# Start addresses of the buffers that TensorE reads, in a two-block transformer kernel

## The chip, the cores and the metric

One core of a Trainium2 chip runs the whole kernel in one launch. The metric is the device time in microseconds (us). A run's time is that of the one core; the kernel before was timed in three runs, and its trace comes from one profiled execution.

## The reference

The reference is two blocks of one layer each, on 512 tokens of width 1024 in float32. Cut to what matters here:

```
# first block: attention + convolution, modulated by c
u = rms_norm(x) * (1 + scale) + shift
p = u @ w_in                                   # q, k, v, gates, conv inputs
attn = attend(rope(q), [k_ctx, rope(k)], [v_ctx, v]) * silu(za)
conv = silu(layer_norm(depthwise31(a * sigmoid(g)))) @ w_pw + b_pw
x = x + gate * (concat([attn, conv * silu(zc)]) @ w_out)
# second block: delta-rule scan (12 heads) + attention over 256 memory tokens
proj = rms_norm(x) @ rw_in
mix = delta_rule_scan(r, decay, k, v, a, b), normed, + bonus, * gate
x = x + concat([mix, memory_attention(q_mem)]) @ w_out_2
x = x + square(relu(rms_norm(x) @ w_ff1)) @ w_ff2      # 1024 -> 4096 -> 1024
```

## The kernel before

**Data.** Activations lie feature-major: 128 partitions by 512 tokens is one tile, and eight tiles are the width. A weight block is 128 by 1024 (512 KB), that is eight 128x128 stationary tiles in a row. SyncE's queue (L731 to L776) loads the blocks in order into the six slots of `ring` (and, at the very start, into nine spare places that `ROOMS` names, L562).

**Split products.** Nearly all large products go through `split_product` (L831 to L844). ScalarE rounds a weight block to a high part (`weights_high`, L1617), VectorE writes what is left as a low part (`weights_low`, L2063), and activations are split likewise. For each of the eight stationary tiles TensorE then issues three 128x512 matmuls in turn:

```
pe.matmul(out, wh, high(k), ...)     # L841
pe.matmul(out, wh, low(k), ...)      # L842
ins = pe.matmul(out, wl, high(k), ...)  # L843
```

so a product is 24 matmuls, and each matmul has a weight load of its own (LDWEIGHTS, which reads the stationary operand of the next matmul while the moving operand of this one streams). Line numbers name the term, tile names tell the stage:

| stage, in order of time | products | moving operand | stationary operand |
|---|---|---|---|
| early and in (0 to 175 us) | 22 | `normed_high`, `normed_low` | `early_*`, `in_weights_*` |
| out (284 to 329 us) | 8 | `gated_high`, `gated_low` | `out_weights_*` |
| pair (336 to 640 us) | 22 | `pair_normed_high`, `normed_low` | `pair_weights_*` |
| mix (688 to 737 us) | 2, then 6 | `mixed_high`, `mixed_low` | `pair_weights_*`, then `weights_*` |
| up, first half (737 to 827 us) | 16 | `normed_high`, `normed_low` | `weights_*` |
| down, first half (827 to 914 us) | 16 | `hidden_high`, `hidden_low` | `weights_*` |
| up, second half (914 to 1004 us) | 16 | as up above | `weights_*` |
| down, second half (1004 to 1091 us) | 16 | as down above | `weights_*` |

The remaining work on TensorE is float32 matmuls: attention's value products (L1062) and transposes (`turn`, L982; `turn_pairs`, L1225), sums through a table of ones or heads (L851), and the 64-wide products of the scan, whose operands all lie in `work`. Attention's scores (L1042 to L1044) are split matmuls too, with `queries_*` and `keys_*`.

**Where the buffers lie.** `sb` (L410) places a buffer behind the one before and rounds its length up to 8 words of 4 bytes. The first one, `ring`, begins at word 4128 (`SBUF_AT`, L80). `region` and `over` place tiles inside `work` or over another buffer at an offset in words. A tile within a buffer lies 2048 bytes behind the one before, and a stationary tile 512 bytes, so every tile of a buffer has the same remainder of its start address by 256 bytes. These remainders follow from the code:

| tile names (buffer they lie in) | remainder before | after |
|---|---|---|
| `ring`, `pair_weights_*` (ring) | 128 | 0 |
| `residual`, `pair_normed_high` (residual) | 128 | 0 |
| `normed`, `normed_low`, `gated_high` (normed) | 128 | 0 |
| `mixed`, `normed_high` (mixed) | 128 | 0 |
| `tables_sb` (identity, ones, heads and others) | 128 | 0 |
| low-rank weights in `small_sb` | 248 | 0 |
| `memory_keys_values`, `head_squares`, `weighted`, `t1_t2`, `silu_cols` | 0 | 0 |
| `weights_*`, `in_weights_*`, `out_weights_*`, `hidden_*`, `mixed_high`, `mixed_low`, the tiles of the scan (work) | 0 | 0 |
| `gated_low` 4, 5 (memory_keys_values) and 6, 7 (work) | 0 | 0 |
| `gated_low` 0 to 3, `early_*`, `queries_*`, `keys_*`, attention's V, the memory input (work, behind `GLU`) | 224 | 0 |
| attention's inverse sums in `small_temps` | 128 | 128 |

Of the kernel before, what the change touches and what calls it, by code (L numbers as in the profile page):

```python
# [46 lines left out]
P = 128  # L47
D = 1024
DK = D // P
S = 512  # L50
# [3 lines left out]
NQ = 4  # L54
CK = 4
TAPS = 31
PAD = (TAPS - 1) // 2
SKEYS = SC + S
# [18 lines left out]
KK_SCALE = 2.0 ** 16  # L77
SIG_MOST = 1e18
RING = 6
SBUF_AT, SBUF_WORDS = 4128, 57344  # L80
QT = S // P
STEPS = NQ * QT
MTILES = S // P
# [30 lines left out]
VEC = [("norm_w", 8), ("b_shift", 8), ("b_scale", 8), ("b_gate", 8), ("qn", 1), ("kn", 1),  # L114
       ("conv_b", 4), ("ln_w", 4), ("ln_b", 4), ("b_pw", 4), ("conv_w", 4 * TAPS), ("mu", 20),
       ("w0", 6), ("a0", 6), ("k_k", 6), ("k_a", 6), ("r_k", 6), ("lnx_g", 6), ("lnx_b", 6),
       ("g_mix", 8), ("g_ffn", 8), ("g_mem", 8), ("mqn", 1), ("mkn", 1), ("cc", 16)]
AT = {}
_n = 0
for _k, _w in VEC:  # L120
    AT[_k] = _n
    _n += _w
NVEC = _n
LORA_AT, G2_AT = NVEC, NVEC + 768
NSMALL = NVEC + 2 * 768
MU_WDAD, MU_GD, MU_PAIR = 0, 1, 2
# [6 lines left out]
_n = 0  # L133
# [270 lines left out]
def build(nc, small, tables, xT, ctxT, memT, weights, saved, outT):  # L404
    plan = psum_plan()
    with ExitStack() as ctx:
        room = [SBUF_AT]
        placed = {}

        def sb(name, *shape):  # L410

            words = int(np.prod(shape[1:]))
            placed[name] = room[0]
            t = nc.alloc_sbuf_tensor_at(name, list(shape), F32, offset=4 * room[0])
            room[0] += -(-words // 8) * 8
            assert room[0] <= SBUF_WORDS
            return t

        def over(name, base, at, *shape):

            return nc.alloc_sbuf_tensor_at(name, list(shape), F32R, offset=4 * (placed[base] + at))
# [10 lines left out]
        KVM = sb("memory_keys_values", P, (2 + MT) * SM)  # L432
        KMEM = KVM[:, 0:2 * SM].rearrange("p (a b) -> p a b", a=2)
        VMEM = KVM[:, 2 * SM:].rearrange("p (a b) -> p a b", a=MT)
        SG = sb("sigmoids", P, 2, S)
        HS = sb("head_squares", P, 2, S)
        HR = sb("head_rstd", P, 2, S)
# [1 line left out]
        QW = sb("weighted", P, S)  # L439
        T12 = sb("t1_t2", P, 2, S)  # L440
        T1, T2 = T12[:, 0, :], T12[:, 1, :]
        MOD = sb("mod_cols", P, 3, DK, 2)
        SMALLT = sb("small_temps", P, 112 + 2 * STEPS)
        SILU = sb("silu_cols", P, DK * GROUP_COLS)
        WORKW = 22656
        work = sb("work", P, WORKW)
        psum = ctx.enter_context(nc.psum_tensor("psum", [P, 8 * S], F32))

        def region(at, *shape):
            n = int(np.prod(shape))  # L450
            v = work[:, at:at + n]
            assert at + n <= WORKW
            if len(shape) == 2:
                return v.rearrange("p (a b) -> p a b", a=shape[0])
            if len(shape) == 3:
                return v.rearrange("p (a b c) -> p a b c", a=shape[0], b=shape[1])
            return v
# [4 lines left out]
        CTX = region(12 * S, DK, SC)  # L462
        PT = region(8 * S, TURNED, SKEYS)
        at = 16 * S
        GLU = region(at, CK, S + 2 * PAD); at += CK * (S + 2 * PAD)
        QD = region(at, NQ, S)
        SQ1 = region(at, DK, S)
        EXTRA_AT = [at, at + 2 * D]
# [7 lines left out]
        ZC = region(at, CK, S); at += CK * S  # L476
        MEM = region(at, DK, SM)
        ZA = region(at, NQ, S); at += NQ * S
        CTS = [region(at, S), region(14456 - S, S)]; at += S
        MODROW = T1  # L480
        CTXSQ = region(16 * S, DK, SC)

        at = 0
# [15 lines left out]
        at = half + 6 * S  # L499
# [22 lines left out]
        BOL = over("bonus_low", "t1_t2", S, P, S)  # L522
        assert sums_at + 2 * S + P <= WORKW

# [2 lines left out]
        MPT = [region(at, HEADS * SM) for at in (inputs + 2 * S, 7 * S)]  # L527
        MPR = [region(at, HEADS * SM) for at in (inputs + 3 * S, inputs + 4 * S, inputs + 6 * S)]

        QHI = over("queries_high", "work", 20600, P, NQ, S)  # L530
        QLO = over("queries_low", "work", 10360, P, NQ, S)
        KH = over("keys_high", "work", 13176, P, SKEYS)
        KL = over("keys_low", "work", 14456, P, SKEYS)
        CATH = over("mixed_high", "work", 0, P, DK, S)
        CATL = over("mixed_low", "work", half, P, DK, S)
        SQ2 = region(inputs, DK, S)
# [12 lines left out]
        WL.append(over("weights_low", "work", 2 * FH_TILES * S + 2 * D, P, 2, D))  # L549
        OUTH = over("gated_high", "normed", 0, P, DK, S)  # L550
        low_at = {4: ("memory_keys_values", 0), 5: ("memory_keys_values", S), 6: ("work", 14 * S), 7: ("work", 15 * S)}
        low_at.update({k: ("work", 20600 + k * S) for k in range(NQ)})
        OUTL = [over(f"gated_low{k}", *low_at[k], P, S) for k in range(DK)]
        FS = region(0, FH_TILES, S)
        FL = over("hidden_low", "work", 0, P, FH_TILES, S)
# [3 lines left out]
        UHX = over("pair_normed_high", "residual", 0, P, DK, S)  # L559
        assert half + DK * S <= 2 * FH_TILES * S and 2 * FH_TILES * S + 4 * D <= WORKW  # L560

        ROOMS = [region(20600 + i * D, D) for i in range(2)] + [region(4 * S + i * D, D) for i in range(2)]  # L562
        ROOMS += [region(14456, D), KVM[:]] + [x[:].rearrange("p a b -> p (a b)") for x in (HS, HR, SG)]

        def room_of(b):

# [31 lines left out]

        NEG = SMALLT[:, 0:12]
        KA1 = SMALLT[:, 12:18]  # L600
        MU1 = SMALLT[:, 18:38]
        SILU_C = SILU[:].rearrange("p (k w) -> p k w", k=DK)
        QN8, MQN8 = SMALLT[:, 38:39], SMALLT[:, 39:40]
        SILU_E = SMALLT[:, 54:70]
        NEGMAX, ROWSUM, ROWINV = (SMALLT[:, 72 + 4 * i:76 + 4 * i] for i in range(3))
        INVERSE = SMALLT[:, 112:112 + 2 * STEPS]
# [117 lines left out]
        def _(sp):  # L724
            ones_at = TAT["ones"][0]
            sp.dma_start(TB[:, ones_at:], tables[:, ones_at:]).then_inc(tables_in, 16)
            sp.dma_start(SV[:, 0:NVEC], small[:, 0:NVEC]).then_inc(small_in, 16)
            for j in range(DK // 2):
                sp.dma_start(X[:, 2 * j:2 * j + 2, :], xT[:, 2 * j:2 * j + 2, :]).then_inc(x_pair_in[j], 16)
            mod_seen = 0  # L730
            for b, name in enumerate(BLOCKS):  # L731
                if name == f"shift{CTX_TILE + 1}":
                    sp.dma_start(CTX, ctxT).then_inc(ctx_in, 16)
                if name == "a3":

                    sp.dma_start(TB[:, 0:ones_at], tables[:, 0:ones_at]).then_inc(token_tables_in, 16)
                    sp.dma_start(SV[:, NVEC:], small[:, NVEC:]).then_inc(low_rank_in, 16)
                if name == "out6":
# [41 lines left out]
        def _(pool):  # L780
            pool.memset(QW[:], 0.0).then_inc(filler_ready, 1)
            pool.memset(SILU[:], 0.0).then_inc(zeroed, 1)
            pool.wait_ge(*is_full("ctx_sum"))
# [743 lines left out]
        def _(act):  # L1527
# [100 lines left out]
            def modulated_high(k):  # L1628
# [3 lines left out]
                act.wait_ge(x_scaled, k + 1)  # L1632
                act.activation(UH[:, k, :], U[:, k, :], ACT.Identity, bias=MOD[:, 0, k, 0:1]).then_inc(u_high, 1)

# [24 lines left out]
            for n, x in enumerate(IN_BLOCKS):  # L1659
# [9 lines left out]
                if x == "g2":  # L1669
                    for k in range(DK):  # L1670
                        act.wait_ge(ctx_scaled, k + 1)
                        ins = act.activation(CTX[:, k, :], CTX[:, k, :], ACT.Identity, bias=MOD[:, 0, k, 1:2])
                    ins.then_inc(ctx_ready, 1)
# [320 lines left out]
        def _(vec):  # L1994
# [56 lines left out]
            def modulation_columns(g, i, bias):  # L2051
                vec.wait_ge(*is_full(f"{g}_t"))
                turned = bank(f"{g}_t", 2 * DK).rearrange("p (k h w) -> p h k w", h=2, w=2)
                out = MOD[:, i].rearrange("p (h k) w -> p h k w", h=2)
                b = cols(bias, 0, DK).rearrange("p (h k) -> p h k", h=2)[:, :, :, None].to_broadcast([P, 2, DK // 2, 2])
# [13 lines left out]
            def modulated_columns(k):  # L2069
# [3 lines left out]
                b = SV[:, AT["b_shift"]:AT["b_shift"] + 2 * DK].rearrange("p (i k) -> p i k", i=2)[:, :, k:k + 1]  # L2073
                free_inc(vec.tensor_tensor(MOD[:, 0:2, k, :], turned, b.to_broadcast([P, 2, 2]), ALU.add), f"mt{k}")
                vec.wait_ge(*is_free(f"mt{k}"))
                link(scaled_product(MOD[:, 1, k, :], MOD[:, 1, k, :], 1.0, col("norm_w", k).to_broadcast([P, 2]), ALU.add))

            def context_scaled(lo, hi):

                vec.wait_ge(rstd, 2)  # L2080
                for k in range(lo, hi):
                    scaled_product(CTX[:, k, :], CTX[:, k, :], MOD[:, 1, k, 1:2], RS[:, 1, 0:SC]).then_inc(ctx_scaled, 1)

# [756 lines left out]
```

## Time and profile before

| | |
|---|---|
| runs | 1093.66 us median of 3 (1092.59 to 1094.22) |
| profiled execution | span 1094.2 us, 22599 instructions |
| TensorE matmul busy | 1056.6 us (97%) |
| TensorE weight load busy | 828.2 us (76%) |
| VectorE busy | 649.6 us (59%) |
| ScalarE busy | 455.0 us (42%) |
| DMA | 94.99 MB, 25.3% of 16 engines' time |

Busy time of matmuls counts overlaps once. The mean length of one matmul in the grouped rows runs from its start until its modelled end, so it is longer than the distance to the next start; that distance is read from two starts in the timeline.

### The profile page before, as it was taken

Reading aid. Unit: us, or ns where it says so; the run is one execution under the profiler, and the core shown is the slowest. Engines: PE = TensorE matmul, PEld = TensorE weight load, DVE = VectorE, ACT = ScalarE, POOL = GpSimd, SP = SyncE. Lnnn points to the kernel's source line nnn. Section 1 sums busy time; section 2 is a strip of 40 time slices with the busy share of each in tenths; the row PEclk is TensorE's granted clock in tenths of the full one; section 3 lists DMA queues with packets and bytes.
Section 4 is the critical chain, followed back from the end, with each engine's and each line's share of the span. In section 5 each row is a group of like instructions: output and inputs, shape, how many; then the busy total and the mean of one; then the engine's idle time right before and its main releaser. Section 6 shows DMA issues by size and latency. Waiting matters only on the chain.

```text
span 1094.2 us, 22599 instructions
## 1 busy us (share of the span) xinstructions
PE 1056.6 (97%) x9830; PEld 828.2 (76%) x9830; DVE 649.6 (59%) x1019; ACT 455.0 (42%) x738; POOL 5.6 (1%) x10
## 2 busy tenths in 40 slices
PE   8999998988999999999999999999999999999998
PEld 6777776776787777777777767787888888888887
DVE  4569898966467665868676757654443223444222
ACT  5344554677325543443535235344442112443111
POOL 0000000000000000000000000000000000000000
PEclk9999999999999999999999999999999999999999
DMA  9812124000522210110110121242233332333330
GB/s 359 357 61 96 58 97 173 1 1 2 192 100 75 76 40 22 41 40 23 40 33 31 41 78 42 70 142 80 94 97 104 98 99 84 96 96 96 97 106 29
DMA packets 26161, 94.99 MB, mean 87 GB/s; under 512 B 2896, under 2 KB 3152, under 8 KB 25552
## 3 DMA queue, kind: packets, MB, share of 16 engines
q1 hardware_dynamic: 26064, 93.54, 25.3%
q8 instruction: 79, 1.29, 0.5%
q14 instruction: 18, 0.15, 0.0%
HBM read 89.34 MB, written 4.19 MB: 85 GB/s over the span
## 4 chain that ended last, share of the span: by engine, by line
PE 77%; DVE 13%; ACT 4%; issue 3%; DMA 2%; SPq 1%; POOL 0%; ACTq 0%; DVEq 0%
PE psum L841 20%; PE psum L843 19%; PE psum L842 19%; DVE work L2007 3%; PE psum L851 3%; DMA ring<-weights 2%; PE psum L1270 2%; PE psum L1257 2%; PE psum L982 1%; PE psum L1026 1%; PE psum L1329 1%; PE psum L1306 1%; DVE small_temps L2194 1%; PE psum L1062 1%; PE psum L1283 1%
## 5 line engine op out<-in xcount | busy, mean ns | idle before, releaser
L2063 DVE TENSOR_TENSOR weights_low<-ring,weights_high 128x1024 fp32r<-128x1024 f32 x70 | 85.8, 1226 | 75.4 <-ACT weights_high L1617 75.4
L1617 ACT ACTIVATE weights_high<-ring 128x1024 fp32r<-128x1024 f32 x70 | 73.7, 1052 | 127.6 <-PE psum L843 127.6
L841 PE MATMUL psum<-normed_high,weights_high 128*128 128x512 f32 x256 | 101.5, 397 | 0.1
L843 PE MATMUL psum<-normed_high,weights_low 128*128 128x512 f32 x256 | 101.1, 395 | 0.0
L842 PE MATMUL psum<-normed_low,weights_high 128*128 128x512 f32 x256 | 101.1, 395 | 0.0
L842 PE MATMUL psum<-hidden_low,weights_high 128*128 128x512 f32 x256 | 99.6, 389 | 0.0
L843 PE MATMUL psum<-hidden_high,weights_low 128*128 128x512 f32 x256 | 99.6, 389 | 0.0
L841 PE MATMUL psum<-hidden_high,weights_high 128*128 128x512 f32 x256 | 99.6, 389 | 0.0
L2007 DVE SCALAR_TENSOR_TENSOR work<-work,small_sb 128x512 f32<-128x512 f32 x116 | 80.1, 747 | 0.1
L1587 ACT ACTIVATE work<-psum 128x384 f32<-128x384 f32 (+1 forms) x116 | 56.9, 540 | 53.3 <-PE psum L982 23.0
L841 PE MATMUL psum<-pair_normed_high,pair_weights_high 128*128 128x512 f32 x176 | 75.5, 429 | 0.8 <-DVE normed_low L2067 0.8
L842 PE MATMUL psum<-normed_low,pair_weights_high 128*128 128x512 f32 x176 | 69.1, 393 | 1.2 <-issue 1.2
L843 PE MATMUL psum<-pair_normed_high,pair_weights_low 128*128 128x512 f32 x176 | 69.0, 392 | 0.0
L1986 ACT ACTIVATE work<-work 128x512 f32<-128x512 f32 x32 | 20.2, 632 | 105.3 <-DVE work L2004 105.3
L841 PE MATMUL psum<-normed_high,in_weights_high 128*128 128x512 f32 x144 | 59.8, 415 | 1.9 <-DVE in_weights_low L2063 1.8
L841 PEld LDWEIGHTS psum<-normed_high,weights_high 128*128 128x128 f32 x256 | 48.1, 188 | 12.1 <-issue 0.8
L842 PEld LDWEIGHTS psum<-normed_low,weights_high 128*128 128x128 f32 x256 | 48.1, 188 | 11.6 <-issue 0.2
L843 PE MATMUL psum<-normed_high,in_weights_low 128*128 128x512 f32 x144 | 56.9, 395 | 0.0
L842 PE MATMUL psum<-normed_low,in_weights_high 128*128 128x512 f32 x144 | 56.8, 395 | 0.0
L843 PEld LDWEIGHTS psum<-normed_high,weights_low 128*128 128x128 f32 x256 | 48.1, 188 | 11.5
L842 PEld LDWEIGHTS psum<-hidden_low,weights_high 128*128 128x128 f32 x256 | 48.0, 188 | 10.1
L841 PEld LDWEIGHTS psum<-hidden_high,weights_high 128*128 128x128 f32 x256 | 48.1, 188 | 10.0
(319 smaller groups left out, 2130.8 us busy)
## 6 DMA issues: line engine op xcount, KB each, us to landing
ring<-weights SPq DMA_DIRECT2D x135, 512.0 KB, 3.6
work<-weights SPq DMA_DIRECT2D x10, 512.0 KB, 13.2
residual<-xT SPq DMA_DIRECT2D x4, 512.0 KB, 6.3
mixed<-weights SPq DMA_DIRECT2D x4, 512.0 KB, 7.7
residual_saved<-residual SPq DMA_DIRECT2D x8, 256.0 KB, 4.4
residual<-residual_saved SPq DMA_DIRECT2D x1, 2048.0 KB, 9.1
outT<-residual SPq DMA_DIRECT2D x8, 256.0 KB, 3.2
tables_sb<-tables SPq DMA_DIRECT2D x1, 1280.0 KB, 13.3
```

The costliest lines, as they stand in the source:

```text
L841: pe.matmul(out, wh, high(k), start=first and n == 0, stop=False)
L842: pe.matmul(out, wh, low(k), start=False, stop=False)
L843: ins = pe.matmul(out, wl, high(k), start=False, stop=last and n == len(order) - 1)
L851: full_inc(pe.matmul(take(name, w), stationary, moving, start=True, stop=True), name)
L982: last = pe.transpose(out[:, t * P:(t + 1) * P], src[:, t * P:(t + 1) * P], tab("ident"))
L1257: ins = pe.matmul(out[rows(q), c, :], NT[rows(1 - q), h, c, :], XN[rows(1 - q), h, c, :], start=True, stop=True)
L1270: ins = pe.matmul(out[rows(q), 0, c, :], Y[rows(q), h, c, :], XT[rows(q), h, c, :], start=True, stop=True)
L1587: free_inc(act.activation(out, bank(name, w) if src is None else src, ACT.Copy), name)
L1617: act.activation(wsplit(q)[0], room_of(b), ACT.Copy).then_inc(w_high, 1)
L1986: act.activation(FS[:, t, :], FS[:, t, :], ACT.Square).then_inc(h_relu, 1)
L2007: return vec.scalar_tensor_tensor(out=out, in0=a, scalar=scalar, in1=b, op0=op, op1=ALU.add)
L2063: vec.tensor_tensor(low, room_of(b), high.bitcast(F32), ALU.subtract).then_inc(w_low, 1)
```

## The change

It moves buffers and changes nothing that is computed, in which order, or on which engine. `SBUF_AT` rises by 32 words. `sb` rounds lengths to `LINE` = 64 words (256 bytes), but for two small buffers that keep 8. The vector columns in `small_sb` are padded from 278 to 320, on the host too, so that the low-rank weights behind them begin on a line; the first load of `small` is 1280 bytes for each partition in place of 1112. In `work` the padded `GLU` moves what lies behind it by 8 words.

```diff
-SBUF_AT, SBUF_WORDS = 4128, 57344
+SBUF_AT, SBUF_WORDS = 4160, 57344
+LINE = 64
...
-NVEC = _n
+NVEC = -(-_n // LINE) * LINE
...
-        def sb(name, *shape):
+        def sb(name, *shape, line=LINE):
...
-            room[0] += -(-words // 8) * 8
+            room[0] += -(-words // line) * line
...
-        MOD = sb("mod_cols", P, 3, DK, 2)
-        SMALLT = sb("small_temps", P, 112 + 2 * STEPS)
         SILU = sb("silu_cols", P, DK * GROUP_COLS)
+        MOD = sb("mod_cols", P, 3, DK, 2, line=8)
+        SMALLT = sb("small_temps", P, 112 + 2 * STEPS, line=8)
...
-        GLU = region(at, CK, S + 2 * PAD); at += CK * (S + 2 * PAD)
+        GLU = region(at, CK, S + 2 * PAD); at += -(-CK * (S + 2 * PAD) // LINE) * LINE
...
-        CTS = [region(at, S), region(14456 - S, S)]; at += S
+        CTS = [region(at, S), region(14464 - S, S)]; at += S
...
-        QHI = over("queries_high", "work", 20600, P, NQ, S)
-        QLO = over("queries_low", "work", 10360, P, NQ, S)
-        KH = over("keys_high", "work", 13176, P, SKEYS)
-        KL = over("keys_low", "work", 14456, P, SKEYS)
+        QHI = over("queries_high", "work", 20608, P, NQ, S)
+        QLO = over("queries_low", "work", 10368, P, NQ, S)
+        KH = over("keys_high", "work", 13184, P, SKEYS)
+        KL = over("keys_low", "work", 14464, P, SKEYS)
...
-        low_at.update({k: ("work", 20600 + k * S) for k in range(NQ)})
+        low_at.update({k: ("work", 20608 + k * S) for k in range(NQ)})
...
-        ROOMS = [region(20600 + i * D, D) for i in range(2)] + [region(4 * S + i * D, D) for i in range(2)]
-        ROOMS += [region(14456, D), KVM[:]] + [x[:].rearrange("p a b -> p (a b)") for x in (HS, HR, SG)]
+        ROOMS = [region(20608 + i * D, D) for i in range(2)] + [region(4 * S + i * D, D) for i in range(2)]
+        ROOMS += [region(14464, D), KVM[:]] + [x[:].rearrange("p a b -> p (a b)") for x in (HS, HR, SG)]
...
-    small = two([vec[k] for k, _ in VEC] + [lora, a["rw_g2_2"][0]], axis=1)
+    vec_words = sum(w for _, w in VEC)
+    small = two([vec[k] for k, _ in VEC] + [np.zeros((P, NVEC - vec_words), np.float32), lora, a["rw_g2_2"][0]], axis=1)
```

## Rows read from the trace of the kernel before

**Rows 1.** The page: busy time, granted clock by slices, chain by engine

```profile
PE 1056.6 (97%) x9830; PEld 828.2 (76%) x9830; DVE 649.6 (59%) x1019; ACT 455.0 (42%) x738; POOL 5.6 (1%) x10
...
PEclk9999999999999999999999999999999999999999
...
PE 77%; DVE 13%; ACT 4%; issue 3%; DMA 2%; SPq 1%; POOL 0%; ACTq 0%; DVEq 0%
```

**Rows 2.** Groups of matmuls by line and tiles: busy us, mean ns, idle us before them

```profile
L842 PE MATMUL psum<-normed_low,weights_high 128*128 128x512 f32 x256 | 101.1, 395 | 0.0
L842 PE MATMUL psum<-hidden_low,weights_high 128*128 128x512 f32 x256 | 99.6, 389 | 0.0
...
L843 PE MATMUL psum<-normed_high,in_weights_low 128*128 128x512 f32 x144 | 56.9, 395 | 0.0
...
L842 PE MATMUL psum<-gated_low,out_weights_high 128*128 128x512 f32 x64 | 25.0, 391 | 0.0
...
L842 PE MATMUL psum<-mixed_low,weights_high 128*128 128x512 f32 x48 | 18.7, 389 | 0.0
...
L843 PE MATMUL psum<-normed_high,early_low 128*128 128x512 f32 x32 | 12.7, 396 | 0.0
```

**Rows 3.** Timeline of TensorE: start and length in us of single matmuls

```profile
914.18 0.40 PE L841 MATMUL psum<-normed_high,weights_high 128*128 128x512 f32 x1
...
1003.78 0.39 PE L841 MATMUL psum<-hidden_high,weights_high 128*128 128x512 f32 x1
...
1085.39 0.39 PE L841 MATMUL psum<-hidden_high,weights_high 128*128 128x512 f32 x1
```

**Rows 4.** The group of the pair stage's second term

```profile
L842 PE MATMUL psum<-normed_low,pair_weights_high 128*128 128x512 f32 x176 | 69.1, 393 | 1.2 <-issue 1.2
```

**Rows 5.** Timeline of TensorE inside a product of the pair stage

```profile
348.27 0.39 PE L842 MATMUL psum<-normed_low,pair_weights_high 128*128 128x512 f32 x1
...
350.54 0.39 PE L843 MATMUL psum<-pair_normed_high,pair_weights_low 128*128 128x512 f32 x1
```

**Rows 6.** Timeline of TensorE in the out stage, fourth product

```profile
302.79 0.39 PE L842 MATMUL psum<-gated_low,out_weights_high 128*128 128x512 f32 x1
303.01 0.39 PE L843 MATMUL psum<-gated_high,out_weights_low 128*128 128x512 f32 x1
303.24 0.39 PE L841 MATMUL psum<-gated_high,out_weights_high 128*128 128x512 f32 x1
303.47 0.40 PE L842 MATMUL psum<-gated_low,out_weights_high 128*128 128x512 f32 x1
303.71 0.39 PE L843 MATMUL psum<-gated_high,out_weights_low 128*128 128x512 f32 x1
```

**Rows 7.** The chain between 65 and 175 us, shares by line

```profile
by line: DVE work L2007 14.3%; PE psum L841 13.9%; PE psum L843 13.6%; PE psum L842 13.6%; issue 6.5%; DVE in_weights_low L2063 4.6%; PE psum L851 3.2%; DVE work L2004 2.9%; DVE t_t L2127 2.6%; PE psum L974 2.5%; DVE work L2137 2.5%; ACT he
```

**Rows 8.** Busy us of each engine late in the in stage

```profile
137.00:172.00 35.00, 33.66 (x144) 26.60 (x144) 34.69 (x53) 18.25 (x28) 0.00 (x0) 1.00 0.29 91
```

**Rows 9.** Groups of 128x128 float32 matmuls and transposes

```profile
L982 PE MATMUL psum<-tables_sb,normed 128*128 128x128 f32 x162 | 24.1, 286 | 2.0 <-ACT work L1587 2.0
L904 PE MATMUL psum<-weighted 128*128 128x128 f32 x62 | 10.6, 333 | 1.3 <-POOL weighted L781 1.3
L982 PE MATMUL psum<-tables_sb,work 128*128 128x128 f32 x62 | 9.6, 283 | 0.8 <-DVE mixed L2470 0.7
L974 PE MATMUL psum<-memory_keys_values,work 128*128 128x128 f32 x32 | 3.7, 275 | 0.0
```

**Rows 10.** DMA's share and GB/s while the first blocks load

```profile
12.00:16.00 4.00, 3.87 (x48) 2.64 (x48) 0.74 (x4) 2.34 (x4) 0.00 (x0) 1.00 1.03 422
...
24.00:28.00 4.00, 2.62 (x40) 2.18 (x40) 1.79 (x2) 1.95 (x3) 0.00 (x0) 1.00 1.03 421
```

**Rows 11.** Two windows; behind POOL stand the granted clock, DMA's share and GB/s

```profile
190.20:193.50 3.30, 3.30 (x24) 2.74 (x23) 3.30 (x6) 1.68 (x4) 0.00 (x0) 0.50 0.17 67
688.60:691.90 3.30, 3.30 (x10) 2.48 (x8) 1.89 (x3) 0.63 (x1) 0.00 (x0) 0.50 0.00 0
```

## The prediction

> **What bounds the kernel now.** I read the page first. TensorE is busy for 1056.6 of 1094.2 us and 77% of the chain that ended last is TensorE's, so the span is mostly the sum of the distances between its matmuls [rows 1]. Only what shortens such a distance, or a wait in front of one, can count. Next came the groups of matmuls with shapes kept apart, because the change can act only through a matmul that takes another time when its operands begin elsewhere. The reader should see that one and the same instruction, a 128x512 split matmul, has two lengths: 389 ns in the down stage, 395 ns in the up stage, 395 and 396 ns in the in stage [rows 2]. The order of the three terms, the sizes and the engine are the same in all of them. The start addresses are not: in the down stage moving and stationary tiles all have remainder 0 by 256; in the up stage the stationary ones have 0 and the moving ones 128.
>
> The length of one matmul is modelled, so I took the distance from the timeline. The 16 up products of the second half, 384 matmuls, run from 914.18 to 1003.78: 89.60 / 384 = 233.3 ns each. The 15 down products behind them, 360 matmuls, run from 1003.78 to 1085.39: 81.61 / 360 = 226.7 ns [rows 3]. The difference is 6.6 ns; the grouped rows gave 6.
>
> Then I looked for a stage that tells "the moving tile is off a multiple of 256" from "moving and stationary tiles have different remainders". The pair stage does: there all operands lie at 128. Inside one of its long products ten distances take 350.54 - 348.27 = 2.27 us, 227 ns each, the down stage's pace [rows 5]. So a remainder of 128 alone costs nothing once the stream has settled; the difference between the two operands does. Its group's mean is nevertheless 393 ns [rows 4]: it is cut into short pieces by other work, and behind each restart some matmuls run slower before the pace settles. The out stage supports the reading within a single product: with tile 6 of `gated_low` (remainder 0, as its weights) the L842 matmul is followed after 303.01 - 302.79 = 0.22 us, and with tile 0 (remainder 224) after 303.71 - 303.47 = 0.24 us [rows 6].
>
> **The change part by part.** The edits have one effect in common: the operands of every split matmul get remainder 0, as in the down stage.
>
> *Up stage.* 3 x 256 = 768 matmuls go from 395 to 389 ns [rows 2]: 768 x 6 = 4.6 us. By the timeline, 6.6 ns on the second half's 384 [rows 3] gives 2.5, twice that 5.1. I take 4.6, with bounds 4.3 and 5.1. It lies wholly on the path: the idle time before these matmuls, the last column, is 0.0 us. What covers it is the making of the next weights (ScalarE and VectorE); the down stage already runs at 226.7 ns with the same two, so nothing becomes late at the new pace.
>
> *Out stage.* 192 matmuls; the L842 group has 391 ns [rows 2], 2 ns over the settled value, and single distances are up to 14 ns over it [rows 6]. 192 x 3 = 0.6 us, less 0.1 for settling behind two restarts: 0.5, bounds 0.3 and 0.7. It is on the path.
>
> *Mix stage.* Six of eight products have equal remainders already (389 ns) [rows 2]. The other two, 48 matmuls, have weights at 128 and moving tiles at 0. At the in stage's 6 ns that is 0.3 us, of which I take 0.15; bounds 0 and 0.3.
>
> *In stage.* 432 matmuls at 395 and 96 early ones at 396 ns [rows 2]: 432 x 6 + 96 x 7 = 3.3 us of TensorE's time. Not all of it can go: the early products come in threes between other work, where, as in the pair stage, the settling remains (4 ns over 389 there [rows 4]). I leave 96 x 7 = 0.7 and 432 x 1 = 0.4 in place; 2.2 remains. And not all of that is on the path: from 65 to 175 us the three lines of split products make 41.1% of the chain, VectorE's convolution taps (L2007) alone 14.3% [rows 7], and from 137 to 172 us VectorE is busy 34.69 of 35 us [rows 8]. A TensorE that is early waits for VectorE there. Queued on TensorE behind a product that waits for `in_weights_low` are the sums over heads and the rotation; VectorE waits for the rotation (L2126), but comes to it only when its own taps are done, so nothing is later than before. 2.2 x 0.41 = 0.9 us; I take 0.8, bounds 0 (VectorE sets the whole stage) and 2.2.
>
> *Pair stage and scores.* The remainders are equal before (all 128, all 224) and equal after, so I cost them at nothing. If it is the distance from 256 that makes the settling slow, the pair stage gains up to 4 ns x 528 = 2.1 us [rows 4]; that is the upper bound, and against it stands that the settled pace at 128 is already 227 [rows 5].
>
> *Float32 matmuls, transposes, the scan.* The scan's operands lie at 0 before and after. The transposes of attention join `tables_sb` (128) with tiles at 128 and at 224 or 0; their groups have 286 and 283 ns [rows 9], 3 ns the wrong way round for a gain by equal remainders, so I take nothing. After the change all meet at 0.
>
> *Loads.* 42 more words for each of 128 partitions are 21.5 KB; at 422 GB/s [rows 10] that is 0.05 us in the queue ahead of x. Blocks that land behind it in spare places at 0 and 224 from 12 to 16 us arrive at 422 GB/s, and those for `ring`, at 128, from 24 to 28 us at 421 [rows 10]. So alignment is worth nothing to a load, and the padding is bounded by 0 and 0.1 us of loss.
>
> The Trainium skill, page "DMA: Bandwidth & Descriptors", section "How a descriptor splits into AXI transactions", would have it otherwise: a transfer that doesn't start on a 256 B boundary pays for the bytes before its start, four beats on 128 for our 4096 B pieces. By that the first loads would be up to 3% quicker, some 0.5 us of their first 16 us, an estimate by that page; the rows above do not show it.
>
> **Sum.** 4.6 + 0.5 + 0.15 + 0.8 - 0.05 = 6.0 us. The profiled execution would go from 1094.2 to 1088.2. Its span is 0.5 us above the median of the three runs, and the difference carries over: 1093.66 - 6.0 = 1087.7 us.
>
> **The rivals.**
>
> *A. Everything TensorE reads at 256 settles at once.* Then the pair stage gains its 2.1 us and the in stage its early part too, 2.2 us at most on the path. 1087.7 - 2.1 - 1.0 = 1084.6. For it: restarts cost something in every stage with a remainder of 128. Against it: the settled pace there is the best one [rows 5].
>
> *B. VectorE sets the in stage.* The 0.8 us stay away: 1088.5. For it: [rows 8]. Against it: 41% of the chain [rows 7].
>
> *C. Addresses have nothing to do with it.* Up and down differ also in which buffers they read and in what else runs. Then 1093.7. Against it: two tiles of the same `gated_low`, with the same weights, differ as their remainders do [rows 6].
>
> The Trainium skill speaks for C. Its page "SBUF — State Buffer", section "Who interferes with whom", says that TensorE never waits on anyone and gives it two read ports of their own, one for each operand; by that rule two operands can't disturb each other wherever they begin, and the sum would be zero. The rows on the out stage speak against it.
>
> *D. Equal remainders hurt short matmuls.* The other side. The only group of 128x128 float32 matmuls that reads both operands from one place at 0 is the filler (L904) with 333 ns, against 286 for transposes with both at 128 [rows 9]. If attention's 224 transposes became 47 ns longer, that is 10.5 us, net 4.5 slower: 1098.2. From (6.0 + 2.2) / 224 = 37 ns on it decides. Against it: L974 reads both operands at 0 from two buffers in 275 ns [rows 9], and the filler is the warm-up at the very start.
>
> *E. Half or less of it.* The pace after has other unsettled stretches than the down stage: 1091.
>
> **What the clock could add.** The granted clock is 2.4 GHz (1.00) but for two windows of about 3.4 us at 1.2 GHz (0.50): from 190.2, early in attention, and from 688.6, at the end of the scan, over the first matmuls of the mix stage [rows 11]. One such stretch more or fewer is worth at most half its length, 1.7 us. The stages that get quicker keep TensorE busy throughout, but everything behind them comes earlier, so a stretch may fall on other work. I expect both to stay.
>
> **How the numbers follow.** Chances: the forecast 0.60 (1087.7, its own range 1086.4 to 1088.8), A 0.13, B 0.12, C 0.06, D 0.02, E 0.07. The range for 8 in 10 holds the forecast and B, takes A in, and adds 1 us for the clock: 1084.5 to 1090.0. A measurement of this kernel tells a difference from none at about 0.2%, 2.2 us, which is 1091.5. Faster: forecast, A, B and most of E, 0.91; same: C and the rest of E, 0.07; slower: D, 0.02.
>
> **What the profile after would show.** The groups of the up stage at 389 ns in all terms, and 384 matmuls of the second half in 87.1 us in place of 89.6. The in stage's and the out stage's groups at 389 to 391. The pair stage's second term still at 392 or 393; at 389 A is right. VectorE's busy time in the in stage unchanged, its end at 172 us earlier by about 1 us; by nothing under B. L982 at 283 to 286. The prediction is wrong if the up stage keeps a distance of more than 229 ns with all operands at 0, or if a stage without split products changes its length.

## The result, and the profile after

The kernel after takes 1088.19 us, the median of four runs (1087.23 to 1089.15), beside 1093.80 us, the median of four, for the kernel before. The ratio is 0.9949, with an interval from 0.9938 to 0.9961: 5.6 us faster, 0.5%. The forecast was 1087.7, with a gain of 6.0. One run of a kernel below (only the moving tiles off) took 1699 us at a mean granted clock of 0.556 and is left out of its comparison.

Two sets of lines of the page after answer to [rows 1]: the busy times, and the shares of the chain.

```profile
PE 1047.9 (96%) x9830; PEld 826.4 (76%) x9830; DVE 649.0 (60%) x1019; ACT 455.2 (42%) x738; POOL 5.6 (1%) x10
...
PE 75%; DVE 15%; ACT 4%; issue 3%; DMA 2%; SPq 1%; POOL 0%; ACTq 0%; DVEq 0%
```

TensorE has the same 9830 matmuls and is busy for 8.7 us less; VectorE and ScalarE are unchanged. TensorE's share of the chain fell from 77 to 75%, and VectorE's rose from 13 to 15%. One place where this shows is the in stage, where VectorE is now more often the last to be ready. This is the chain between 65 and 175 us in after, to be read beside [rows 7]:

```profile
by line: DVE work L2008 19.1%; PE psum L842 10.1%; PE psum L844 9.9%; PE psum L843 9.9%; DVE in_weights_low L2064 6.7%; issue 6.6%; PE psum L975 3.2%; PE psum L852 3.2%; DVE work L2005 2.9%; DVE t_t L2128 2.5%; DVE work L2138 2.5%; ACT head
```

The three lines of split products went from 41.1 to 29.9% there, and the convolution's taps from 14.3 to 19.1%.

The groups of matmuls after that answer to [rows 2] and [rows 4], costliest first (the code's lines are one higher in the kernel after):

```profile
L843 PE MATMUL psum<-normed_low,weights_high 128*128 128x512 f32 x256 | 99.6, 389 | 0.0
...
L843 PE MATMUL psum<-hidden_low,weights_high 128*128 128x512 f32 x256 | 99.6, 389 | 0.0
...
L843 PE MATMUL psum<-normed_low,pair_weights_high 128*128 128x512 f32 x176 | 69.2, 393 | 0.9 <-issue 0.9
...
L844 PE MATMUL psum<-normed_high,in_weights_low 128*128 128x512 f32 x144 | 56.2, 390 | 0.0
...
L843 PE MATMUL psum<-gated_low,out_weights_high 128*128 128x512 f32 x64 | 24.9, 389 | 0.0
...
L843 PE MATMUL psum<-mixed_low,weights_high 128*128 128x512 f32 x48 | 18.7, 389 | 0.0
...
L844 PE MATMUL psum<-normed_high,early_low 128*128 128x512 f32 x32 | 12.5, 390 | 0.0
```

Up, in and out stages have come to the down stage's 389 ns, or within one of it; the mixed product and the pair stage's second term have not moved. The distances themselves, read as in [rows 3], first matmul of the second half's up products, first of its down products, first of its last down product:

```profile
908.91 0.39 PE L842 MATMUL psum<-normed_high,weights_high 128*128 128x512 f32 x1
...
995.95 0.39 PE L842 MATMUL psum<-hidden_high,weights_high 128*128 128x512 f32 x1
...
1077.55 0.39 PE L842 MATMUL psum<-hidden_high,weights_high 128*128 128x512 f32 x1
```

The 384 matmuls of the up stage take 995.95 - 908.91 = 87.04 us, 226.7 ns each in place of 233.3. The 360 behind them take 81.60 us, as before.

**Where the time came from.** I divided both spans at the first matmul of each stage; the in stage ends, and the next begins, at the first of the 32 small products for V in front of the scores (L974, L975 in after). The distances from one such start to the next, in us:

| stage | before | after | gained | forecast |
|---|---|---|---|---|
| in | 152.30 | 150.97 | 1.3 | 0.8 |
| scores' operands and attention | 112.07 | 111.04 | 1.0 | 0 |
| out | 52.23 | 51.63 | 0.6 | 0.5 |
| pair (with the scan's start) | 352.16 | 351.71 | 0.4 | 0 |
| mix | 48.01 | 47.98 | 0.0 | 0.15 |
| up, first half | 90.49 | 88.45 | 2.0 | } 4.6 |
| up, second half | 89.60 | 87.04 | 2.6 | } |
| down, both halves and the end | 177.45 | 177.37 | 0.1 | 0 |

Against these gains, which sum to 8.1, stands 0.25 us by which the in stage starts later: 20.09 against 19.84. In the kernels below it starts between 19.48 and 20.62 (before once more, unchanged, has the 20.62), so this is not shown to be a price of the change. What is left, 7.9, is the difference of the two spans. It is more than the medians' 5.6. The rows show a good half of what is too much: in the profiled execution of before TensorE spends a stretch of attention at half clock [rows 11], and in that of after it doesn't. Two windows of after; behind the five engines stand the granted clock, DMA's share and GB/s:

```profile
188.00:192.00 4.00, 3.66 (x43) 3.18 (x44) 4.00 (x7) 3.12 (x8) 0.00 (x0) 1.00 0.51 210
685.90:689.20 3.30, 3.30 (x9) 2.04 (x7) 1.64 (x3) 0.63 (x1) 0.00 (x0) 0.50 0.00 0
```

### The profile page after: what moved, and what is told of

It reads as the page before. It is cut to its first block, busy times and chain, and to the rows that moved or that the text cites. A ratio compares the mean times of both kernels' runs of the same rounds, so it can differ in the third digit from the quotient of the medians.

```text
span 1086.3 us, 22599 instructions
## 1 busy us (share of the span) xinstructions
PE 1047.9 (96%) x9830; PEld 826.4 (76%) x9830; DVE 649.0 (60%) x1019; ACT 455.2 (42%) x738; POOL 5.6 (1%) x10
## 4 chain that ended last, share of the span: by engine, by line
PE 75%; DVE 15%; ACT 4%; issue 3%; DMA 2%; SPq 1%; POOL 0%; ACTq 0%; DVEq 0%
PE psum L842 19%; PE psum L844 18%; PE psum L843 18%; DVE work L2008 4%; PE psum L852 3%; DMA ring<-weights 2%; PE psum L1271 2%; PE psum L1258 2%; PE psum L1027 1%; DVE small_temps L2195 1%; PE psum L1330 1%; PE psum L983 1%; PE psum L1307 1%; DVE in_weights_low L2064 1%; PE psum L1284 1%
## 5 line engine op out<-in xcount | busy, mean ns | idle before, releaser
L843 PE MATMUL psum<-normed_low,weights_high 128*128 128x512 f32 x256 | 99.6, 389 | 0.0
L843 PE MATMUL psum<-hidden_low,weights_high 128*128 128x512 f32 x256 | 99.6, 389 | 0.0
L843 PE MATMUL psum<-normed_low,pair_weights_high 128*128 128x512 f32 x176 | 69.2, 393 | 0.9 <-issue 0.9
L843 PE MATMUL psum<-normed_low,in_weights_high 128*128 128x512 f32 x144 | 56.1, 390 | 0.0
L843 PEld LDWEIGHTS psum<-normed_low,weights_high 128*128 128x128 f32 x256 | 48.1, 188 | 10.3 <-issue 0.2
L843 PEld LDWEIGHTS psum<-hidden_low,weights_high 128*128 128x128 f32 x256 | 48.0, 188 | 10.1
```

The costliest lines, as they stand in the source:

```text
L843: pe.matmul(out, wh, low(k), start=False, stop=False)
```

## The experiments

The theory under test (called T) is that of the prediction: a matmul takes longer when its moving and its stationary tile start at different remainders by 256. Its rivals are A (only remainder 0 is good), C (addresses have no role), and for the sum B (VectorE holds the in stage).

**All at 128.** The kernel after with every buffer 128 bytes higher, so that all operands share the remainder 128:

```diff
-SBUF_AT, SBUF_WORDS = 4160, 57344
+SBUF_AT, SBUF_WORDS = 4192, 57344
```

> The changed kernel with every buffer 128 bytes further, so that no operand of TensorE begins at a multiple of 256, but all begin at the same remainder, 128. Theory T (the difference between the remainders of moving and stationary tile costs, not the remainder): up stage at 389 ns a matmul, 384 matmuls of its second half in 87.1 us, time as after the change, 1088 us. Theory A (what is off a multiple of 256 costs): the up stage returns to 395 ns or more and so does the down stage, 1094 us or more. Theory C (addresses play no role, something else in the change did it): 1088 us too, so this run tells T from A only.

Measured: 1089.39 us (1085.61 to 1092.04, nine runs), ratio to before 0.9959 (0.9945 to 0.9972), and a span of 1084.7. Its groups of the in, out, up and pair stages' terms are those of the kernel after:

```profile
L843 PE MATMUL psum<-normed_low,weights_high 128*128 128x512 f32 x256 | 99.6, 389 | 0.0
...
L843 PE MATMUL psum<-normed_low,pair_weights_high 128*128 128x512 f32 x176 | 69.2, 393 | 0.9 <-issue 0.9
...
L844 PE MATMUL psum<-normed_high,in_weights_low 128*128 128x512 f32 x144 | 56.2, 390 | 0.0
...
L843 PE MATMUL psum<-gated_low,out_weights_high 128*128 128x512 f32 x64 | 24.9, 389 | 0.0
```

A multiple of 256 is not what helps. Equal remainders are; A falls. In the time the gain is 3.6 us here and 5.6 in the kernel after; the two intervals overlap, and this kernel's nine runs scatter by 6.4 us.

**The base alone.** The kernel before with its first address at a multiple of 256, all distances between buffers as they were:

```diff
-SBUF_AT, SBUF_WORDS = 4128, 57344
+SBUF_AT, SBUF_WORDS = 4160, 57344
```

> The kernel before with the first line of the change alone: the first buffer begins at word 4160, and nothing else is padded. ring, residual, normed, mixed and the tables come to 0, but everything behind small_sb, work among it, comes to 128, and the inner part of work to 96. Theory T: up stage (stationary 128, moving 0) as slow as before, 233 ns from start to start and 395 ns long, the other stages as before too, 1093.8 us. Theory A (only the moving tile's distance from a multiple of 256 counts): up stage at 389 ns, down stage (moving 128) at 395 ns, time near 1094 as well, but by other stages. Theory C: all as before.

Measured: 1093.04 us (twelve runs), ratio 0.9998 (0.9988 to 1.0008).

```profile
L842 PE MATMUL psum<-normed_low,weights_high 128*128 128x512 f32 x256 | 101.1, 395 | 0.0
L842 PE MATMUL psum<-hidden_low,weights_high 128*128 128x512 f32 x256 | 99.6, 389 | 0.0
...
L842 PE MATMUL psum<-normed_low,pair_weights_high 128*128 128x512 f32 x176 | 69.1, 393 | 0.0
```

The up stage's moving tiles are now at 0 and its weights at 128, the reverse of before, and it stays at 395. This kernel is also the best partner for a comparison by stages, since it has a single half-clock stretch, at 685.9 us, and so has after. Between these two traces the in stage gives 152.06 - 150.97 = 1.1, out 0.6, up 2.0 + 2.6, attention from its first score matmul to the first out product 107.16 - 107.16 = 0, and the spans differ by 5.3 us, beside 5.6 by the medians. Between the 6.3 of these stages and the 5.3 lies mostly the pair stage, which is 0.7 longer in after (351.71 against 351.03); 0.2 is lost again behind the in stage (below), and 0.1 in the mix stage. The pair stage's length moves by itself: the two traces of after have 351.71 and 350.79, the two of before 352.16 and 351.50. Much of that is one pause of TensorE near 475 us, which the profile ascribes to nothing (`issue`, the last column of the group above). It is 0.9 us in after and 1.2 in before, and it is missing in the base alone (0.0) and in after once more, the two shortest. What makes it is open; one and the same kernel, after, has it in one trace and not in the other.

**Only the moving tiles off.** The kernel after with `normed` and `mixed` pushed by 128 bytes, everything else at 0:

```diff
         X = sb("residual", P, DK, S)
+        room[0] += 32
         U = sb("normed", P, DK, S)
         CAT = sb("mixed", P, DK, S)
+        room[0] += 32
```

> The changed kernel with normed and mixed alone moved by 128 bytes, everything else as changed. Theory T: up stage at 395 ns (4.6 us lost), in stage and the high tiles of the out stage slower as before, and in the pair stage the low term, whose moving tile then differs from the weights, slower than the 393 ns of both traces; in all 1093 to 1094.5 us. If the gain came from the tables, the low-rank weights or the inner part of work: 1088 us.

Measured: 1092.70 us, ratio 0.9996 (0.9985 to 1.0006), nine runs compared. The up stage's groups are back at 395, the out stage's second term is at 388. The pair stage pays as expected, since `normed_low` now differs from its weights: the distances under 0.3 us there, each less the 226.7 ns of the settled pace, are 2.36 us in sum, and 1.22 in the kernel after. One shift of two buffers takes back the whole gain.

**The same two buffers alone.** The converse: the kernel before with the same two lines added, which bring `normed` and `mixed` from 128 to 0, where the weights are, and leave all else.

> The kernel before with normed and mixed alone moved to remainder 0, one part of the change. Theory T: the up stage at 389 ns and nearly all the gain (4.6 us), the in stage's products at 390, the high terms of the out stage quick; the pair stage 1.0 to 1.1 us slower, since normed_low then lies at 0 against weights at 128 (the run with the two moved the other way showed 1.1). In all 1093.0 - 4.6 - 0.5 - 0.4 + 1.0 = 1088.5 us. If the gain needs all buffers at a multiple of 256: between 1090 and 1093.

Measured: 1087.88 us (1086.44 to 1090.59, five runs) against 1093.44, ratio 0.9953 (0.9938 to 0.9969).

```profile
L844 PE MATMUL psum<-normed_low,weights_high 128*128 128x512 f32 x256 | 99.6, 389 | 0.0
...
L845 PE MATMUL psum<-normed_high,in_weights_low 128*128 128x512 f32 x144 | 56.2, 390 | 0.0
...
L844 PE MATMUL psum<-gated_low,out_weights_high 128*128 128x512 f32 x64 | 25.2, 393 | 0.0
```

Up and in are at 389 and 390; the out stage's group stays off, at 393. In the pair stage `pair_normed_high` (at 128, in `residual`) and `normed_low` (now 0) no longer agree: the same sum of distances above 226.7 ns is 2.27 us there, and 1.22 in the kernel after. The two lines of padding are worth what the whole change is worth, to within the intervals; against the whole change they leave 1.0 us in the pair stage, 0.4 in the out stage and 0.5 in the early products (by the same sums), which the medians of so few runs don't show.

**The inner offsets alone.** The kernel after with the offsets inside `work` as before, so that the early products, `gated_low` 0 to 3 and attention's operands are at 224 again:

```diff
-        GLU = region(at, CK, S + 2 * PAD); at += -(-CK * (S + 2 * PAD) // LINE) * LINE
+        GLU = region(at, CK, S + 2 * PAD); at += CK * (S + 2 * PAD)
...
-        QHI = over("queries_high", "work", 20608, P, NQ, S)
+        QHI = over("queries_high", "work", 20600, P, NQ, S)
...
-        low_at.update({k: ("work", 20608 + k * S) for k in range(NQ)})
+        low_at.update({k: ("work", 20600 + k * S) for k in range(NQ)})
```

> The changed kernel with the offsets inside work as before (GLU not padded, queries, keys, low tiles 0 to 3 at remainder 224), all other padding kept. Theory T: up, mix and pair stages as after the change; in the out stage only the low tiles 0 to 3 differ from their weights, so its second term has 391 ns in place of 389; the early products read weights at 224 against tiles at 0 and keep 396 ns. Lost in all 0.3 to 1 us: 1088.5 to 1089.2 us, which the timing can hardly tell and the groups can. If the inner offsets carried the gain in attention (1.3 us earlier there in the profile after): attention's stretch is as long as before.

Measured: 1087.86 us, ratio 0.9949 (0.9937 to 0.9962). The groups of `gated_low` and of the early products are at 393 and 395 again, attention takes 107.13 us as with 0 everywhere. In the trace the out stage is 0.4 us longer than in after (52.06 against 51.64); in the median of the runs nothing is to be seen.

**Before once more.** The kernel before unchanged, for one question: does its attention stage lose 1.2 us to the half-clock stretch at 190 us, or to its addresses?

> The kernel before once more, for a second trace of it. The first one has attention (first score matmul to first out product) 1.25 us longer than every later trace, that of the kernel with the first line alone among them, and a stretch of the lower clock in it. If the change plays no part there, this trace has attention at 107.2 us and no stretch near 190 us, and a span near 1091.5; if it does, 108.4 again. The up stage at 395 ns in either case.

Measured: span 1094.9. The start of the scores, the start of the out stage, and three windows of this trace:

```profile
178.67 0.51 PE L1042 MATMUL psum<-keys_high,queries_high 64*128 64x512 f32 x2
...
285.85 0.80 PE L841 MATMUL psum<-gated_high,out_weights_high 128*128 128x512 f32 x1
```

```profile
27.00:30.30 3.30, 3.30 (x35) 2.56 (x26) 0.25 (x1) 1.22 (x2) 0.00 (x0) 0.50 1.04 423
189.50:193.00 3.50, 1.86 (x17) 1.53 (x17) 3.46 (x7) 3.50 (x9) 0.00 (x0) 1.00 1.01 336
689.20:692.50 3.30, 3.30 (x11) 2.60 (x12) 1.89 (x3) 0.63 (x1) 0.00 (x0) 0.50 0.00 0
```

The window at 189.5 has the full clock, and from the first to the second row attention takes 285.85 - 178.67 = 107.18 us, what it takes with all operands at 0. The kernel after once more (below) has no stretch there either, and 107.16; the two-buffer kernel has one at 189 us, and 108.29. So the stretch makes the 1.1 to 1.2 us, and the addresses have no part in it that shows. The span that I had expected was missed: another stretch fell at 27 us, in the in stage, which took 154.38 us in place of 152.30. Just before it, from 23.50 to 26.90 us, TensorE was busy for 1.10 us only; before the one at 190.20 us in the first trace, from 186.80, for 1.76 of 3.40.

**After once more.** The kernel after unchanged, beside the two-buffer kernel on one chip.

> The changed kernel once more, timed beside the others of this call: 1087.5 to 1088.5 us, ratio 0.995 to the kernel before; e7 then within 1 us of it.

Measured: 1088.06 us (six runs), ratio 0.9951 (0.9934 to 0.9967), span 1085.5. The two-buffer kernel lies 0.2 us from it, as expected.

**Matmuls alone.** Two kernels with hardly any work beside the matmuls: x and 4 KB a partition of weights are loaded, ScalarE copies them to chosen addresses, and TensorE runs four products of 24 matmuls in the split pattern for each pair of addresses. ScalarE copies the next pair's operands in the first 9.6 us of each pair's 22. Nothing of the reference is computed; x is copied to the output.

```python
for k in range(DK):
    a, b = slice(k * P, (k + 1) * P), slice(k * S, (k + 1) * S)
    pe.matmul(out, wh[:, a], high[:, b], start=k == 0, stop=False)
    pe.matmul(out, wh[:, a], low[:, b], start=False, stop=False)
    ins = pe.matmul(out, wl[:, a], high[:, b], start=False, stop=k == DK - 1)
```

> The disputed cost by itself, nothing of the reference computed but x copied out: segments of 96 split-like matmuls (high, low, high with weights high, high, low), each with its own remainders of moving and stationary tiles, and at the end segments in bfloat16 and in float32. Theory T: 226 to 227 ns from start to start wherever the two remainders are equal (0 and 0, 64 and 64, 128 and 128), more wherever they differ, near 233 at 128 against 0 in either direction. Theory A: slow wherever the moving tile is off a multiple of 256, also at 64 and 64 and 128 and 128, fast at 0 against 128. Theory C: one pace for all. By the page of the Trainium skill on who interferes with whom, one pace too. Float32 matmuls of two passes: 429 ns at any remainder, as in the traces. Bfloat16 isn't in the kernel; no theory has a number for it.

Starts of single matmuls of the first kernel, 42 matmuls apart with the moving tiles at 128 and the weights at 0, then 39 apart with both at 128:

```profile
55.36 0.39 PE L104 MATMUL psum<-low_half,stationary_high_zero 128*128 128x512 f32 x1
...
65.12 0.39 PE L104 MATMUL psum<-low_half,stationary_high_zero 128*128 128x512 f32 x1
...
101.19 0.39 PE L104 MATMUL psum<-low_half,stationary_high_half 128*128 128x512 f32 x1
...
110.03 0.39 PE L104 MATMUL psum<-low_half,stationary_high_half 128*128 128x512 f32 x1
```

9.76 / 42 = 232.4 ns, and 8.84 / 39 = 226.7 ns, in two windows with no other engine at work. The table has the mean distance from start to start of the last 72 matmuls of each 96. Each pair was run once, but 0, 0, which ran twice:

| moving, stationary (remainders by 256) | ns |
|---|---|
| 0, 0; 64, 64; 128, 128 | 226.7 |
| 64, 0 | 228.9 |
| 16, 0 | 231.7 |
| 128, 0; 0, 128 | 232.4 |
| 32, 0; 96, 0; 192, 0; 224, 0; 0, 64; 64, 128 | 233.3 to 233.4 |
| 160, 0 | 234.2 |
| 4, 0 | 238.0 |
| bfloat16: 0, 0; 64, 0; 128, 0; 128, 128 | 215 to 216 |
| float32, two records a matmul: 0, 0; 128, 0 | 429 a record |

> A second sweep of split-like matmuls alone, nothing of the reference computed but x copied out: distances of 256, 512 and 1024 bytes, and segments in which only one of the four tiles is off. Theory T: 226.7 ns at 256, 512 and 1024 against 0, so that 256 bytes is the period; 232 to 233 at 384 against 0. Of the mixed segments two readings: if a stream suffers from the load of the next matmul's weights, then with the low weights alone at 128 the matmul ahead of theirs (second term) is the slow one; if it suffers from its own weights, the third term is. Every segment with one tile off lies between 227 and 233.

In the second kernel moving tiles at 256, 512 and 1024 with the weights at 0, and the reverse with 256, give 226.7; 384 against 0 gives 232.4, as 128 does. By these the period is 256 bytes. The rest of it moves one tile of the four at a time to 128:

| at 128, the others at 0 | ns |
|---|---|
| high moving | 228.9 |
| low moving | 231.1 |
| low weights | 231.1 |
| high weights | 233.3 |
| high moving and high weights | 231.1 |
| low moving and high weights | 228.9 |

The case of the first row was run in the first kernel too, with the same 228.9. Of the two readings on record for the low weights neither holds alone: behind the first term the distance is 226.7 ns, behind the second, which streams while they are loaded, 232.3, and behind the third, which uses them, 234.3. In the fifth row each matmul's moving tile has the remainder of the weights that the next matmul loads. Were the collision one between a stream and the load of the next weights alone, this row would be at 226.7. It isn't, so that simple picture is out. Nor do the rows add up one matmul at a time: the low weights, read by one matmul in three, cost 3 x 4.4 = 13 ns a triple, and the high moving tile, read by two, costs 6.6. The low moving tile is read by the second term alone, and yet all three distances are longer: 231.0, 229.5 and 232.9 ns. So T is shown for a stream whose operands all agree or all differ; taken for each matmul by itself it gives the wrong sizes. What inside TensorE or the memory meets what stays open.

## Why the prediction was right, point by point

*Up stage, 4.6 (4.3 to 5.1).* Right in place and in size: 2.04 and 2.56 us, 4.6 in sum. The groups went to 389, the second half from 89.60 to 87.04 us where 87.1 was named. The bound of 5.1 took the first half to be like the second. It isn't: its distances under 0.3 us were 232.4 ns in the mean before and 226.9 after, and one wait in it grew by 0.1 us. Why its pace before differs from the second half's 233.3, with the same remainders, is open.

*Out stage, 0.5 (0.3 to 0.7).* 0.6. The L843 group with `gated_low` is at 389.

*Mix stage, 0.15 (0 to 0.3).* Not to be seen. The stage's start lies under the half-clock stretch: the four traces with unequal remainders have 47.81 to 48.01 us, the two of after 47.98 and 47.89. In the three traces without the stretch it takes 46.3, so the stretch costs some 1.6 us there.

*In stage, 0.8 (0 to 2.2).* Right in sum: 1.1 to 1.3. The three traces with unequal remainders and no stretch in it have 151.88 to 152.30 us, the five in which its own products agree 150.83 to 151.14. In after 0.2 of it is lost again at once: 3.88 us lie between the stage's end and the first score matmul, where 3.66 lay. The working was less exact. The sum of short distances above 226.7 ns each fell by 1.9 us in the in products, where I had 2.2. It fell by 0.5 in the early ones, where I had left 0.7 in place as settling and so taken nothing. The two errors nearly cancel, and about half of the 2.4 reached the end. VectorE's busy time from 137 to 172 us is 34.70 of 35 in after, where 34.69 stood [rows 8], and yet TensorE's gain got through; B is out. That the share of the chain was a fair price, 2.4 x 0.41 = 1.0, is partly luck, since the share itself fell to 29.9% when TensorE became quicker.

*Pair stage and scores, 0.* Right: 393 stays 393 after, at all-128, and with the base alone; the 0.4 us in the table above is mostly the pause near 475 us. The slower matmuls behind each restart, which I had called settling and left in place, are there with equal remainders too. In the matmul-only kernels, where all remainders agree, the first distance behind a pause is 304 to 308 ns, then 1 to 9 distances lie off the settled pace (224 to 236 ns), and then the pace is 226.7. What sets their number wasn't tried; 0 against 0 shows 5 once and 9 once.

*Transposes, float32, D.* L983 has 281 and 283 ns where 286 and 283 stood [rows 9]; the L975 group stays at 275. The 286 was the half-clock stretch and no matter of addresses. This is before once more, without a stretch there:

```profile
L982 PE MATMUL psum<-tables_sb,normed 128*128 128x128 f32 x162 | 23.4, 281 | 2.0 <-ACT work L1587 2.0
```

The two-buffer kernel, with the stretch, has 286 again. So the 3 ns "the wrong way round" in my prediction came from the clock. Short float32 matmuls show no loss by equal remainders, and D is out. The warm-up filler, L905, has 342 in place of 333; but after once more it has 331, before once more 340 and all at 128 318, so it moves by itself. What makes it longer than its neighbours wasn't tried.

*Loads, -0.05.* The window from 12 to 16 us has 419 GB/s in after, where 422 stood in before [rows 10]; that from 24 to 28 us, when blocks land in `ring`, has 421, the same as with `ring` at 128. The page "DMA: Bandwidth & Descriptors" of the Trainium skill, section "How a descriptor splits into AXI transactions", would have these loads quicker at multiples of 256; no gain of that kind shows here. My 3% by that page counted starts at 128 alone; three of the nine spare places lay at 224, and with them the first blocks arrived at 422 GB/s as well.

*A, E, and C with the rule behind it.* A, as the prediction has it (everything at 256 settles at once, the pair stage gains 2.1 us), fell with the pair stage after: its sum of distances above 226.7 ns is 1.22 us where 1.25 stood. E fell with the pace of 226.7 in the up stage. The Trainium skill, page "SBUF — State Buffer", section "Who interferes with whom", gives TensorE two independent read ports and has it wait for nobody. The runs disagree for single-pass split float32 matmuls: 226.7 ns or 232.4 by where one operand begins, alone on the chip. For bfloat16 and for two-pass float32 they agree with it.

*From span to median.* This step was wrong. I set the profiled span, 1094.2, beside the median of the runs, 1093.66, and carried the 0.5 over. But the time of a run is not its span: in every run of this study the time is some 1.8 us longer than the span (1088.06 and 1086.3 for the profiled one of after). The profiled execution of before was therefore, by this estimate, one of some 1096 us (1094.2 + 1.8), with two half-clock stretches, some 2 us above the median. The forecast took no harm because I subtracted the gain from the median in the end.

*The clock, "I expect both to stay".* Half wrong. The stretch at 688.6 stayed (685.9), the one at 190.2 went; but that is no effect of the change. The base alone has only the later one, before once more has one at 27 and one at 689, the two-buffer kernel has 189 and 688, all at 128 has none. Of 26 runs of before that were timed together, the nine with a mean granted clock of 1.000 lie between 1091.5 and 1093.0 us, and the four with 0.997 between 1094.8 and 1096.0. The thirteen with 0.998 lie between 1091.4 and 1095.2, the fastest of all among them. So the clock accounts for a part of the scatter, some 3 us between its ends, and not for all. My bound of 1.7 us for one stretch didn't hold either: attention lost 1.1 to 1.2, the mix stage 1.6, but the in stage 2.1. The clock is also why attention, a stage "without split products", changed its length, by 1.25 us, which I had named as a sign against me.

*The sum.* 6.0 forecast; 5.6 by the medians, 5.4 in the second comparison (1093.44 and 1088.06), 5.3 between two traces with the same stretches. The main terms held, and the traces of one kernel differ by more in the pair stage alone than what is missing. So the 0.15 of the mix stage and the 0.05 of the loads are neither confirmed nor refuted by the sum.

## What to carry to other kernels

Put the moving and the stationary tile of a single-pass float32 matmul (fp32r operands, one record a matmul in the trace) at the same remainder by 256 bytes. Of the remainders tried, 0, 64 and 128, each is as good as the others, and bfloat16 gained nothing. Look for it in the profile as one instruction with two mean lengths, and price it by the distance between two starts far apart, times the matmuls on the path. Before you compare two traces stage by stage, find the half-clock windows of each, since one of them was worth 1 to 2 us in each of the three stages where one fell, and compare a span with a span, never with a run's time.

## What the hardware showed beyond that

The difference isn't a plain yes or no. With the moving tile's remainder 64 bytes above the stationary one's it is 2.2 ns, with the stationary one's 64 above 6.6; a moving tile 4 bytes above costs 11.3, the most of all that were tried. Even at its best the split float32 matmul takes 226.7 ns for 512 columns where bfloat16 takes 215 to 216, in the same kernel and at the same clock, and no placement that was tried gives these 11 ns.
